# Recurrent queries of a hybrid encoder layer: weights as the stationary operand in four column quarters, in place of tokens in two halves

**Profiler page.** How to read it: one execution, slowest core, us unless ns; L and a number is a source line. 1 busy time by engine, 2 the same in 40 slices (tenths; PEclk the granted TensorE clock), 3 DMA queues, 4 the chain that set the end, 5 groups by cost and what they waited for, 6 DMA issues and landing times.

```text
span 322.4 us, 8792 instructions; the slowest of 8 cores (319.8 to 322.4 us)
## 1 busy us (share of the span) xinstructions
PE 312.8 (97%) x3912; PEld 237.1 (74%) x3912; DVE 139.0 (43%) x377; ACT 117.6 (36%) x255; POOL 3.3 (1%) x11
## 2 busy tenths in 40 slices
PE   8799999999999999999999999999999999999993
PEld 3588898677777777999876979778667667575731
DVE  0763899959753530022149534315100440505062
ACT  1745886031318342300363312324121550504262
POOL 0010000000020000000000000000000000000000
PEclk9999999999999999999999999999999999999998
DMA  6999999559999995999604999999994999999921
GB/s 152 343 306 314 338 340 336 206 180 296 322 345 339 354 343 184 300 313 358 246 10 137 319 309 341 336 336 353 358 292 175 301 319 353 341 349 337 344 102 35
DMA packets 16482, 91.55 MB, mean 284 GB/s; under 512 B 1853, under 2 KB 4797, under 8 KB 6461
## 3 DMA queue, kind: packets, MB, share of 16 engines
q1 hardware_dynamic: 15997, 90.33, 82.9%
q10 hardware_dynamic: 448, 0.66, 0.8%
HBM read 90.72 MB, written 0.26 MB: 282 GB/s over the span
## 4 chain that ended last, share of the span: by engine, by line
PE 93%; DMA 2%; DVE 1%; ACT 1%; issue 0%; DVEq 0%; ACTq 0%
PE ps L739 31%; PE ps L749 16%; PE ps L666 9%; PE ps L667 9%; PE ps L668 9%; PE ps L1074 5%; DMA raw<-ws 2%; PE ps L960 2%; PE ps L791 2%; PE ps L892 1%; PE ps L966 1%; PE ps L782 1%; PE ps L897 1%; PE ps L793 1%; PE ps L868 1%; PE ps L1050 1%
## 5 line engine op out<-in xcount | busy, mean ns | idle before, releaser
L1366 DVE SCALAR_TENSOR_TENSOR cv<-ps,par,cv 128x64 f32<-128x64 f32 x88 | 18.9, 277 | 51.0 <-ACT cv L1125 50.4
L739 PE MATMUL ps<-raw,x2T 128*64 128x256 f32 x352 | 39.6, 380 | 0.0
L739 PE MATMUL ps<-raw,h_own 128*64 128x256 f32 x320 | 36.5, 382 | 0.0
L739 PEld LDWEIGHTS ps<-raw,x2T 128*64 128x64 f32 x352 | 24.9, 137 | 13.9 <-issue 2.4
L739 PEld LDWEIGHTS ps<-raw,h_own 128*64 128x64 f32 x320 | 22.2, 137 | 11.1 <-issue 0.5
L1125 ACT ACT_TABLE_LOAD x14 | 18.0, 1283 | 14.9 <-PE ps L749 13.0
L666 PE MATMUL ps<-hH,wH 128*128 128x512 f32 x48 | 19.0, 397 | 2.6 <-DVE hL L1366 2.6
L1141 ACT ACTIVATE wH<-raw 128x2048 fp32r<-128x2048 f32 x7 | 13.4, 1909 | 22.1 <-DMA raw<-ws 13.5
L749 PE MATMUL ps<-raw,x2T 128*2 128x128 f32 x704 | 20.7, 272 | 0.0
L1074 PE MATMUL ps<-raw,act 128*64 128x512 f32 x88 | 20.2, 599 | 0.2 <-DVE act L1359 0.2
L1385 DVE TENSOR_TENSOR wL<-raw,wH 128x2048 fp32r<-128x2048 f32 x7 | 16.0, 2286 | 9.2 <-ACT wH L1141 9.2
(11 more groups left out here) (302 smaller groups left out, 556.6 us busy)
## 6 DMA issues: line engine op xcount, KB each, us to landing
raw<-ws SPq DMA_DIRECT2D x76, 1024.0 KB, 15.1
xtok<-xw SPq DMA_DIRECT2D x1, 2048.0 KB, 20.8
vr<-ws SPq DMA_DIRECT2D x2, 1024.0 KB, 9.1
xg<-xT SPq DMA_DIRECT2D x3, 512.0 KB, 11.3
raw<-ws SPq DMA_DIRECT2D x4, 256.0 KB, 8.9
raw<-ws SPq DMA_DIRECT2D x2, 512.0 KB, 11.9
memT<-memT SPq DMA_DIRECT2D x1, 1024.0 KB, 6.1
decay<-decay SPq DMA_DIRECT2D x1, 528.0 KB, 11.8
```

The lines of the kernel that those rows point to most:

```text
L739: pe.matmul(own, xo[:, kk, :], v[:, k, OB * s:OB * s + OB], start=kk == 0, stop=kk == n - 1, skip_group_check=True)
L1366: emit(dve.scalar_tensor_tensor(o, a, s, b, op0, op1), to)
```

**Old kernel.**

| | before |
|---|---|
| time, median of 3 runs | 323.8 us (323.05 to 323.81) |
| span of the profiled execution, slowest core | 322.4 us |
| spans of the 8 cores | 319.8 to 322.4 us |
| mean granted TensorE clock, by core | 0.995 to 0.997 |
| PE (TensorE matmul) busy | 312.8 us, 97% of the span |
| PEld (TensorE weight load) busy | 237.1 us, 74% |
| DVE (VectorE) busy | 139.0 us, 43% |
| ACT (ScalarE) busy | 117.6 us, 36% |
| chain that ended last, share of PE | 93% |
| read from HBM | 90.72 MB, 282 GB/s over the span |

**Computes.**

```python
h = rms_norm(x, norm_mix_g)                        # (512, 1024)
rq, rk, rv, rg, sq, sk, sv, hq, hf, hi, ho, gates = split(h @ w_in)   # hq: (512, 512), 4 heads of 128

qf = silu(hq) * (dk ** -0.5)                       # dk = 128
fg = lb + (1 - lb) * sigmoid(hf)
Gc = cumsum(log(fg)) in each block of 16 tokens
q_in = qf * exp(Gc)                                # enters the products with the keys
```

**Modification.**

`hq` leaves the pair. Its weights, 32 columns at a time, become the stationary operand in a column quarter of the array; the 66 tokens, own and near together, stream past. For each of the 8 row tiles there are 16 such matmuls, 4 groups of 128 features times 4 quarters. The result has features in the partitions, so it isn't turned. The tokens are a new sum `hT` of the two parts of the activations, made by VectorE. The norm factor now varies along the free axis, so VectorE multiplies it in from PSUM, and ScalarE's Silu runs on SBUF after that, in one instruction. The weights of `sq` come ahead of those of `hq` in the stream, and so do the matmuls. On VectorE the multiplication stands ahead of the rotation of `sq`, whose result takes the memory of `rrow`.

```diff
@@ stream
+    halves("sq", "w_in", [C_SQ + 64 * h + d for h in SW_ORDER for d in range(64)])
     halves("hq", "w_in", span(C_HQ, 512))
-    halves("sq", "w_in", [C_SQ + 64 * h + d for h in SW_ORDER for d in range(64)])
...
+SW = 32
...
@@ psum_groups
-    add("rq", 0, "rq"); add("hq", 1, "hqb"); add("sq", 2, "sqb")
+    add("rq", 0, "rq"); add("sq", 2, "sqb"); add("hq", 1, "hqb")
...
-    add("sqT", 4); add("hqT", 5)
+    add("sqT", 4)
...
@@ tiles
+        hT = at("hT", HX, [P, KD, W])[:, :, T:2 * T]
-        hqs, sPB, yc = at("hqs", o, [P, BW]), ...
+        hqs, sPB, yc = at("hqs", o, [P, SW_H * T])[:, 0:HT].rearrange("p (a t) -> p a t", a=H), ...
...
@@ TensorE
+            def standing(slots, name, x):
+
+                claim(name)
+                n = 4 * len(slots)
+                for i, slot in enumerate(slots):
+                    pe.wait_ge(*landed(M_OF[slot]))
+                    v = raw[RAW[M_OF[slot]][0]][:, :].rearrange("p (k c) -> p k c", c=512)
+                    for k in range(4):
+                        kk = 4 * i + k
+                        for a in range(4):
+                            for s in range(P // SW):
+                                o = ps[SW * s:SW * s + SW, G[name].bank, T * a:T * a + T]
+                                c = P * a + SW * s
+                                last = pe.matmul(o, v[:, k, c:c + SW], x[:, kk, :], start=kk == 0 and a == 0,
+                                                 stop=kk == n - 1, skip_group_check=True)
+                    last.then_inc(split_used, 1)
...
-            tiled_pair((["hqa", "hqb"], "hq"), (["sqa", "sqb"], "sq"), (h_own, h_near))
+            tiled(["sqa", "sqb"], "sq", (h_own, h_near))
+            pe.wait_ge(EV["h_T"], 1)
+            standing(["hqa", "hqb"], "hq", hT)
...
-            pe.wait_ge(*read("hq"))
-            turned("hqT", hqs)
...
@@ ScalarE
-            scaled("hq", hqs, ACT.Silu, selB)
+            act.wait_ge(*read("hq"))
+            do(hqs[:, :, :], hqs[:, :, :], ACT.Silu, "hq_s")
...
@@ VectorE
             rotate("rq", 4, T, 0, rqr[:, :], "rq_rope")
+            tt(hT, hH[:, :, 0:T].bitcast(F32), hL[:, :, 0:T].bitcast(F32), ALU.add, "h_T")
...
+            dve.wait_ge(*made("hq"))
+            tt(hqs[:, :, :], bank("hq", P, 0, HT).rearrange("p (a t) -> p a t", a=H),
+               rrow[:, 0:T].unsqueeze(1).to_broadcast([P, H, T]), ALU.mult, "hq")
             rotate_sq()
...
-            dve.wait_ge(*made("hqT"))
-            dve.wait_ge(*q.last)
-            stt(qin[:, :, :], bank("hqT", P, 0, HT).rearrange("p (a t) -> p a t", a=H), float(P) ** -0.5, Fb[:, :, :],
-                ALU.mult, ALU.mult, "hqT")
+            dve.wait_ge(EV["hq_s"], 1)
+            dve.wait_ge(*q.last)
+            stt(qin[:, :, :], hqs[:, :, :], float(P) ** -0.5, Fb[:, :, :], ALU.mult, ALU.mult)
```

More of the change, by code:

```diff
@@ L454, in build @@
         o = room(4 * SW_H * T)
-        hqs, sPB, yc = at("hqs", o, [P, BW]), at("sPB", o, [64, SW_H, T]), at("yc", o, [P, BW])
+        hqs, sPB, yc = at("hqs", o, [P, SW_H * T])[:, 0:HT].rearrange("p (a t) -> p a t", a=H), at("sPB", o, [64, SW_H, T]), at("yc", o, [P, BW])
         tA, tB = at("tA", AX, [P, 512]), at("tB", AX + 2048, [P, 512])
@@ L515, in build @@
             "set_up first_in first_in1 second_in1 x_in0b first_hi first_lo second_in x_hi x_lo std rstd fn_arg trig wide csr lb_arg lb_exp sig rk_rope "
-            "khat hg_keys hg_q rq_rope sk_rope sq_rope "
+            "h_T hq_s khat hg_keys hg_q rq_rope sk_rope sq_rope "
             "s_max s_exp s_prob xw_hi xw_lo sc_hi sc_lo "
```

**Predicted.** TensorE, 97% busy and 93% of the chain of waits, was taken to set the end. New hq's 8.5 us less 5.95 us removed gave +2.5 us: 326.2 us forecast, 322.2 to 328.6 us in 8 of 10 cases.

**After the run.** The kernel now needs 3.3% more time.

| | before | after |
|---|---|---|
| time, median (4 runs each) | 323.43 us (322.92 to 323.81) | 334.12 us (334.06 to 334.20) |
| ratio, 95% interval | | 1.0329 (1.0312 to 1.0346) |
| span of the profiled execution, slowest core | 322.4 us | 332.3 us |
| mean over the 8 cores: end of rq to start of the first gate g0 | 25.0 us | 33.3 us |
| mean over the 8 cores: start of g0 to the end | 240.2 us | 241.5 us |

The change makes the kernel 10.7 us slower; 326.2 us was forecast, 2.8 us above this measurement of the kernel before. In some later executions single cores ran for some 160 us at a granted TensorE clock of 0.81 and took over 20 us longer; their times are not compared with undisturbed ones, and stops, stages or undisturbed cores are read instead.

A forecast was written before the change was run, and what follows sets the result against it.

The forecast's parts named there:

- The direction: Whole kernel: slower by over 0.3% at chance 0.66, within 0.3% at 0.14, faster by over 0.3% at 0.20.
- the prediction's own sum: TensorE's time for hq: 8.5 us come and 5.95 us go, so +2.5 us.
- What bounds the stage: Where the change acts, TensorE sets the end: busy 97% of the span, 93% of the chain of waits.
- What goes: On TensorE, hq's half of the pair, 5.4 us, and its turn, 0.55 us: together 5.95 us.
- What comes: New hq on TensorE: 256 recorded instructions paced by weight loads, 8.2 to 9.0 us, taken as 8.5 us.
- The price of 1.0 to 1.1 ns per standing column: New hq's weight loads: 32 columns cost 32 to 35 ns if loads of different quarters go one after the other.
- The rival way named in the prediction: In hq, loads into different quarters overlap: about 16 ns an instruction, 4.1 us in all, time 322.0 us; no separate chance given.
- waits on VectorE at the recurrence's products: First recurrence product: 4.9 us of slack holds although VectorE starts its scans later, with hq ending some 3 us later.

**Why the prediction was wrong.**

The forecast was slower by 2.4 us (2.8 us against the measurement used here), and the kernel got slower by 10.7 us. The main cause is that TensorE ran out of instructions twice in the new stage, for 6.0 us in the mean of the cores; the prediction had no term for that. The direction held by luck: with the new hq at its measured price the prediction's own sum would have been 1.5 us faster.

**What bounds the stage.** Said: TensorE, 97% busy, sets the end. Right: what its program lost between the queries of the retention and the first gate, 8.3 us in the mean of the cores (25.0 to 33.3 us), reached the end.

**What goes.** Said: 5.4 us of hq and 0.55 us of its turn. About right: taken to the start of the next row they are 5.33 and 0.48 us, and neither comes back elsewhere. The sum itself, 323.8 + 8.5 - 5.95, gives 326.35 us and not 326.2; that changes nothing.

**What comes: the step that failed first.** Said: 256 recorded matmuls at the pace of their weight loads, 32 to 35 ns each, 8.5 us in all. Measured: 16 ns each, 128 in 2.05 us, and 4.3 us for the stage without its stops. The price of 1.0 to 1.1 ns per standing column was read from loads of 66 and 128 columns, which do not go to one column quarter after another. Here four loads in a row go to four column quarters, and the pace is nearly that of streaming, for which the prediction had 15 ns for 66 columns. The rival way named in the prediction, 16 ns and 4.1 us by overlapping loads, was right on this term. That the quarters are the reason is not shown by itself, as no run loads 32 columns into the same quarter each time. The Trainium skill, "TensorEngine Tiling (Array Packing)", section "Key Properties", says that different tiles can do loads and matmuls in parallel; the 16 ns agree. The Trainium skill, "TensorE: Matmul & The Clock Gate", section "The mechanism", has loads overlap running matmuls only where the row group differs. By the same page of the Trainium skill, section "LDWEIGHTS (loading the stationary operand)", columns / 1.2, 32 columns make an estimated 27 ns, 6.8 us for 256. The row group is the same for all of them here and 16 ns were measured; the measurement decides.

**What was left out: the supply of instructions, the main cause.** The prediction priced what the instructions do, not that they have to be fetched. At 16 ns for a matmul and its load, a block of 256 instructions lasts 2.05 us. TensorE ran out of program twice in the stage on every core, 0.8 and 5.1 us in the mean. Each of these stops ended 1.2 to 1.6 us after a 16 KB packet of the instruction queue. That the stops are at blocks' ends was shown by 16 recorded matmuls added at the start, which moved them from 110 and 238 to 94 and 222. That density makes them was shown from two sides. 128 short matmuls added to the kernel before made a stop of 4.7 to 6.2 us there; and all the new matmuls spread among long ones made none, in a kernel that also kept DMA quiet and took 325.3 us, where with DMA as quiet and the matmuls close together stops of 0.6 and 1.6 us stayed. That the weight loads make the stop long was shown by holding them back during the stage: the second stop fell to 1.6 us, as the packet of instructions began 1.2 us and not 4.7 us after the first stop, and the kernel took 327.8 us in place of 334.1 us.

**A sequel of the stop: the clock.** TensorE was idle for 3.9 to 6.1 us, and the granted clock fell from 1.00 to 0.50 (2.4 to 1.2 GHz) in that time. After it the last 18 matmuls, two turns and the own part of the next projection, rg, ran slower; rg's own part alone took 5.3 us to the start of the next row in the mean, in place of 3.6, and with the others it is 2.4 us. With the loads held back the clock stayed at 1.00 on 7 of 8 cores.

**A wait for a bank, also left out.** The queries of the attention, sq, now come first and take a PSUM bank that VectorE has not yet read empty: 1.38 us on every core. With the two banks exchanged the gap was gone. The prediction looked for waits on VectorE at the recurrence's products, where no wait of TensorE came up indeed, and not at the point where the order was changed.

**The sum of the stretch**, in means over the cores: stops 6.0 us (0.82 + 5.14), clock 2.4 us, bank 1.4 us, less 5.33 + 0.48 - 4.3 = 1.5 us that the new hq saves. That makes +8.3 us, as measured. Another 1.3 us is lost after g0, 0.8 of it in one stop at about 270 us of a kernel whose program has grown by 312 recorded instructions, so that its blocks end elsewhere. This stop too is one for instructions: it ends 1.3 to 1.5 us after an instruction packet, and with 16 recorded matmuls more at the start it came 15 earlier, after 3097 in place of 3112 counted from rq, on the three cores that showed it. That gives 9.7 us in the mean span of the cores, 9.9 us in that of the slowest. The rest to 10.7 us lies between the profiled executions and the medians.

**What to carry to other kernels.**

Before cutting work on TensorE into many short matmuls, count instructions as well as columns: a stage that uses up two blocks of 256 instructions in 4 us, while DMA is loading weights at full rate, can stop TensorE until the next block has come, 5 us here, and a long stop costs the clock too. Leaving DMA quiet around such matmuls cut the two stops from 6.0 to 2.2 us, and spreading them among long ones as well removed them; neither kernel was faster than the one before. By the figures of the next section spreading alone, 4.2 us a block, would not be enough while weights are being loaded (an estimate; it was not run). An idle time that the profile puts down to "issue", and that recurs every 128 recorded matmuls, is the sign. When two stages change places, look up for each of them what held its PSUM bank before.

**What the runs showed of the hardware.**

- Matmuls with 32 standing columns in rotating column quarters, with 66 streamed columns, go at 16 ns a recorded matmul, each with a load; those with 2 standing and 32 streamed columns at 9 ns (206 in 1.89 us).
- With DMA nearly idle, a block used up in 2.05 us was followed by stops of 1.4 to 2.0 us, so a block took about 3.5 to 4 us to come, counted from the first matmul of the block before (an estimate, 2.05 us plus the stop). With weights loading at 300 GB/s or more it took about 6 to 8 us. The packet itself takes 0.9 to 2.0 us; what grows under load is mainly the time until it begins, from 1.2 to 4.7 us in the mean. TensorE went on 1.0 to 1.6 us after its end.
- In kernels with the long stop the granted clock, after it had come back from 0.50 to 1.00 for some 2 to 6 us, fell again to 0.81 in some or all cores, for some 160 us. Windows of core 0 of the kernel with the 16 recorded matmuls more at the start:

```profile
75.00:83.00 8.00, 8.00 (x107) 5.25 (x105) 7.83 (x30) 2.34 (x7) 0.00 (x0) 0.80 0.48 155
...
120.00:230.00 110.00, 109.78 (x1351) 90.48 (x1348) 32.35 (x52) 27.73 (x59) 0.00 (x0) 0.81 0.65 219
240.00:340.00 100.00, 99.98 (x1350) 69.14 (x1350) 26.77 (x114) 32.98 (x97) 0.00 (x0) 1.00 0.91 305
```

- Cores of one and the same execution of the changed kernel took 353 us with this stretch and 330 us without it. It came in all 10 executions of kernels with the long stop that were run after the first measurement and in none of the 4 of the first, in none of the 10 with the loads held back, and in 1 of 16 of the kernel before that were run beside them. What brings it on was not shown: the first measurement had second stops of up to 6.1 us without it, and with the two banks exchanged cores with second stops of 5.3 to 6.3 us had it and cores with 4.4 to 6.1 us had not.
